# Differential scores as two matmuls a block, sums in the outputs' bank, and a new order of small steps between the latent heads

**Trace summary.** The page is one execution under the profiler, slowest core; times in us unless marked ns, Lnnn a source line. Parts: engine busy times, 40 slices in busy tenths (PEclk is TensorE's granted clock), DMA queues, the critical chain, the costliest instruction groups (busy, mean ns, idle before and its releaser), DMA issues.

```text
span 1267.0 us, 16841 instructions
## 1 busy us (share of the span) xinstructions
PE 1243.5 (98%) x6244; PEld 1053.1 (83%) x6244; DVE 566.4 (45%) x975; ACT 592.4 (47%) x979; POOL 550.4 (43%) x283
## 2 busy tenths in 40 slices
PE   9999989999999999999989999999999999999999
PEld 8899878788888888888878888887888888888887
DVE  8756687642221022221288888886322210122210
ACT  5779776543322122233377788884433221222320
POOL 4577821364454344456332222223644453344542
PEclk9999999999999999999999999999999999999999
DMA  6221111223232223332221112111323332232331
GB/s 212 86 67 51 50 34 34 63 84 117 99 123 94 68 98 99 106 114 80 67 68 50 58 58 66 50 50 34 116 100 99 102 108 89 84 99 94 114 116 41
DMA packets 29349, 105.95 MB, mean 84 GB/s; under 512 B 3376, under 2 KB 3888, under 8 KB 29296
## 3 DMA queue, kind: packets, MB, share of 16 engines
q1 hardware_dynamic: 29152, 105.20, 25.3%
q10 hardware_dynamic: 144, 0.02, 0.0%
HBM read 103.11 MB, written 2.10 MB: 83 GB/s over the span
## 4 chain that ended last, share of the span: by engine, by line
PE 85%; DVE 8%; ACT 3%; issue 2%; POOL 1%; DMA 0%; SPq 0%; POOLq 0%; ACTq 0%
PE bank L348 23%; PE bank L349 23%; PE bank L352 23%; PE bank L1534 3%; PE bank L1565 2%; PE bank L1481 1%; PE bank L1386 1%; PE bank L374 1%; PE bank L1388 1%; PE bank L1387 1%; DVE cs_lo L1509 1%; PE bank L1058 1%; ACT pn L1106 1%; PE bank L969 1%; PE bank L971 1%
## 5 line engine op out<-in xcount | busy, mean ns | idle before, releaser
L337 POOL TENSOR_TENSOR w_lo<-wraw,w_hi 128x1024 fp32r<-128x1024 f32 (+4 forms) x180 | 456.7, 2538 | 653.7 <-ACT w_hi L325 653.6
L348 PE MATMUL bank<-h_hi,w_hi 128*128 128x512 f32 x896 | 350.9, 392 | 0.1
L349 PE MATMUL bank<-h_lo,w_hi 128*128 128x512 f32 x896 | 349.0, 389 | 0.0
L325 ACT ACTIVATE w_hi<-wraw 128x1024 fp32r<-128x1024 f32 (+4 forms) x180 | 198.2, 1102 | 243.5 <-DVE x L673 125.6
L352 PE MATMUL bank<-h_hi,w_lo 128*128 128x512 f32 x896 | 221.8, 389 | 0.0
L348 PEld LDWEIGHTS bank<-h_hi,w_hi 128*128 128x128 f32 x896 | 168.2, 188 | 36.2 <-issue 1.1
L352 PEld LDWEIGHTS bank<-h_hi,w_lo 128*128 128x128 f32 x896 | 168.2, 188 | 34.9
L349 PEld LDWEIGHTS bank<-h_lo,w_hi 128*128 128x128 f32 x896 | 168.3, 188 | 34.3
L348 PE MATMUL bank<-f_hi,w_hi 128*128 128x512 f32 x352 | 136.9, 389 | 0.0
L349 PE MATMUL bank<-f_lo,w_hi 128*128 128x512 f32 x352 | 136.9, 389 | 0.0
L636 ACT ACTIVATE f_hi<-fa 128x512 f32 (+1 forms) x44 | 27.8, 632 | 217.2 <-DVE fa L662 217.2
(11 more groups left out here) (285 smaller groups left out, 1985.4 us busy)
## 6 DMA issues: line engine op xcount, KB each, us to landing
wraw<-in_w_in SPq DMA_DIRECT2D x120, 512.0 KB, 3.3
wraw<-in_w_down SPq DMA_DIRECT2D x32, 704.0 KB, 4.1
wraw<-in_w_ab SPq DMA_DIRECT2D x20, 512.0 KB, 3.4
x<-in_xt SPq DMA_DIRECT2D x8, 256.0 KB, 6.7
out<-x SPq DMA_DIRECT2D x8, 256.0 KB, 2.0
wraw<-in_w_ab SPq DMA_DIRECT2D x4, 416.0 KB, 6.8
wraw<-in_w_ab SPq DMA_DIRECT2D x2, 384.0 KB, 3.2
wraw<-in_w_ab SPq DMA_DIRECT2D x2, 256.0 KB, 2.8
```

What stands on the lines that cost most here:

```text
L325: nc.scalar.activation(whi[:, s, at:at + width], wraw[:, s, at:at + width], ACT.Copy).then_inc(S("w_hi"), 1)
L337: nc.gpsimd.tensor_tensor(wlo[:, s, at:at + width], wraw[:, s, at:at + width], whi[:, s, at:at + width], ALU.subtract).then_inc(S("w_lo"), 1)
L348: nc.tensor.matmul(out_bank, w, src_hi[kt], start=(kt == 0), stop=False)
L349: nc.tensor.matmul(out_bank, w, src_lo[kt], start=False, stop=False)
```

**Old kernel.**

| what | us |
|---|---|
| median of 3 runs | 1268.74 (1267.94 to 1269.54) |
| the profiled execution's own time | 1269.42 |
| its span in the trace | 1267.0 |
| PE busy in the span | 1243.5 (98%) |
| DVE, ACT, POOL busy | 566.4, 592.4, 550.4 |
| the four differential heads, roughly | 162 to 232 on the trace's clock |

**Reference program.**

```python
def differential_attention(q1, q2, k1, k2, v, lam, scale):
    def block(lo, hi):
        mask = chunk_causal_mask(lo, hi)          # by chunks of 64 frames
        s1 = jnp.einsum('bqhd,bkhd->bhqk', q1[:, lo:hi], k1[:, :hi]).astype(jnp.float32) * scale
        s2 = jnp.einsum('bqhd,bkhd->bhqk', q2[:, lo:hi], k2[:, :hi]).astype(jnp.float32) * scale
        p = masked_softmax(s1, mask) - lam * masked_softmax(s2, mask)
        return jnp.einsum('bhqk,bkhd->bqhd', p.astype(v.dtype), v[:, :hi])
    return sweep_query_blocks(block, q1.shape[1])
...
    out_a = differential_attention(a_q[:, :, :, 0], a_q[:, :, :, 1], a_k[:, :, :, 0], a_k[:, :, :, 1],
                                   a_v, lam, A_QK_DIM ** -0.5)
    out_a = rms_norm(out_a, a_out_norm) * (1.0 - lam_0)
...
    out_b = latent_attention(q_nope, q_rope, k_nope, k_rope, b_v, (B_NOPE_DIM + B_ROPE_DIM) ** -0.5)
    mixed = jnp.concatenate([out_a.reshape(B, S, A_HEADS * A_V_DIM),
                             out_b.reshape(B, S, B_HEADS * B_V_DIM)], axis=-1)
    return mixed @ w_out
```

**Modification.** The differential scores take two matmuls a block where they took three and a mask. The 128 rows of the contraction are filled: one pair of operands (aq1, ak1) has the high and the low part of the queries over each other, against the high part of the keys twice; the other (aq2, ak2) has the queries' high part against the keys' low part, and, in its last 32 rows, the chunk mask that the latent heads already use. Two copies on ACT for each head (a_dup_act) make the second halves, the keys are copied and subtracted for each half by itself, and POOL fills the fixed rows once (a_rows_pool). The last block's scores go into banks of their own, the sum and the spread of a head's output go into the bank of the values, and all four blocks' scores stand in a row in front of them. Low parts of the outputs of three differential heads move from DVE to POOL. Between the latent heads small steps of ACT and DVE change places; in the last latent head the split of a weight chunk and one copy move to the first differential head. At the start of the latent heads POOL makes the low part of a weight chunk ahead of the head pair's preparation, and two projection blocks go ahead of the first transposes on PE.

```diff
-    cmask, _ = place("cmask", [P, 2, 256], F32R)
+    cursor[0] += 4 * 2 * 256
...
-    (bqhi, bqlo), _ = pair("bq", [P, SEQ])
-    (bkhi, bklo), _ = pair("bk", [P, SEQ])
+    aq2, _ = place("aq2", [P, 2, SEQ], F32R)
+    ak2, _ = place("ak2", [P, 2, SEQ], F32R)
+    bqhi, bqlo, bkhi, bklo = aq2[:, 0, :], aq2[:, 1, :], ak2[:, 0, :], ak2[:, 1, :]
...
-    (akhi, aklo), end = pair("ak", [P, SEQ], at=bq0)
-    (aqhi, aqlo), end = pair("aq", [P, 2, SEQ], at=end)
-    assert end <= bq0 + 4 * (4 * SEQ + 4 * NB * A_DIM + 4 * NB * B_ROPE)
+    aq1, end = place("aq1", [P, 2, SEQ], F32R, at=bq0 + 4 * 4 * SEQ)
+    ak1, end = place("ak1", [P, 2, SEQ], F32R, at=end)
...
     def a_score_of(b, j):
         if b < 2:
             return bank[b][:, 256 * j:256 * j + 256]
-        return bank[(2, 6)[j]][:, 0:384] if b == 2 else bank[j][:]
+        return bank[(2, 6)[j]][:, 0:384] if b == 2 else bank[(TRQ, TRK)[j]][:]
 
     def a_scores_pe(pe, u, b):
         if b == 0:
             pe.wait_ge(*at_a("qlo", 2 * u + 2))
-            pe.wait_ge(*at_a("klo", u + 1))
+            pe.wait_ge(*at_a("klo", 2 * u + 2))
+            pe.wait_ge(S("a_dup"), 2 * u + 2)
             if u == 0:
-                pe.wait_ge(S("a_zero"), 4)
+                pe.wait_ge(S("a_rows"), 4)
                 pe.wait_ge(S("h_plo"), 3 * B_HEADS)
...
-            if b == 3:
-                pe.wait_ge(*at_a("e", 8 * u + 2 * j + 2))
             o = a_score_of(b, j)
-            for n, (a, c) in enumerate(((aqhi, akhi), (aqhi, aklo), (aqlo, akhi))):
-                nc.tensor.matmul(o, a[:, j, b * P:(b + 1) * P], c[:, 0:w], start=(n == 0), stop=False,
-                                 skip_group_check=True)
-            last = nc.tensor.matmul(o[:, w - 256:w], ident_r[:], cmask[:, 0 if b == 0 else 1, :], start=False,
-                                    stop=True, skip_group_check=True)
+            for n, (a, c) in enumerate(((aq1, ak1), (aq2, ak2))):
+                last = nc.tensor.matmul(o, a[:, j, b * P:(b + 1) * P], c[:, j, 0:w], start=(n == 0), stop=(n == 1),
...
-            nc.scalar.activation(aqhi[r, j, :], bank[TRQ][r, :], ACT.Copy).then_inc(S("h_qhi"), 1)
+            nc.scalar.activation(aq1[0:A_DIM, j, :], bank[TRQ][r, :], ACT.Copy).then_inc(S("h_qhi"), 1)
         act.wait_ge(*at_a("kt", u + 1))
-        nc.scalar.activation(akhi[:], bank[TRK][:], ACT.Copy).then_inc(S("h_khi"), 1)
+        for j in range(2):
+            r = slice(64 * j, 64 * j + 64)
+            nc.scalar.activation(ak1[0:A_DIM, j, :], bank[TRK][r, :], ACT.Copy).then_inc(S("h_khi"), 1)
+
+    def a_dup_act(act, u):
+        act.wait_ge(*at_a("qhi", 2 * u + 2))
+        nc.scalar.activation(aq2[0:A_DIM, :, :], aq1[0:A_DIM, :, :], ACT.Copy).then_inc(S("a_dup"), 1)
+        act.wait_ge(*at_a("khi", 2 * u + 2))
+        nc.scalar.activation(ak1[A_DIM:P, :, :], ak1[0:A_DIM, :, :], ACT.Copy).then_inc(S("a_dup"), 1)
 
     def a_qk_dve(dve, u):
         for j in range(2):
             dve.wait_ge(*at_a("qhi", 2 * u + j + 1))
             r = slice(64 * j, 64 * j + 64)
-            nc.vector.tensor_tensor(aqlo[r, j, :], bank[TRQ][r, :], aqhi[r, j, :], ALU.subtract).then_inc(S("h_qlo"), 1)
-        dve.wait_ge(*at_a("khi", u + 1))
-        nc.vector.tensor_tensor(aklo[:], bank[TRK][:], akhi[:], ALU.subtract).then_inc(S("h_klo"), 1)
-
-    def a_zero_pool(pool):
+            nc.vector.tensor_tensor(aq1[A_DIM:P, j, :], bank[TRQ][r, :], aq1[0:A_DIM, j, :],
+                                    ALU.subtract).then_inc(S("h_qlo"), 1)
+        for j in range(2):
+            dve.wait_ge(*at_a("khi", 2 * u + j + 1))
+            r = slice(64 * j, 64 * j + 64)
+            nc.vector.tensor_tensor(ak2[0:A_DIM, j, :], bank[TRK][r, :], ak1[0:A_DIM, j, :],
+                                    ALU.subtract).then_inc(S("h_klo"), 1)
+
+    def a_rows_pool(pool):
 
         pool.wait_ge(S("h_s"), 3 * B_HEADS)
         pool.wait_ge(S("pj_add"), 4)
         pool.wait_ge(S("w_lo"), 14 + B_HEADS - 1)
-        for n, t in enumerate((aqhi, aqlo)):
-            nc.gpsimd.memset(t[64:128, 0, :].bitcast(F32), 0.0).then_inc(S("a_zero"), 1)
-            pool.wait_ge(S("a_zero"), 2 * n + 1)
-            nc.gpsimd.memset(t[0:64, 1, :].bitcast(F32), 0.0).then_inc(S("a_zero"), 1)
-            pool.wait_ge(S("a_zero"), 2 * n + 2)
+        for n, t in enumerate((aq2, ak2)):
+            nc.gpsimd.memset(t[A_DIM:M0, :, :].bitcast(F32), 0.0).then_inc(S("a_rows"), 1)
+            pool.wait_ge(S("a_rows"), 2 * n + 1)
+            nc.gpsimd.tensor_copy(t[M0:P, 1, :], t[M0:P, 0, :]).then_inc(S("a_rows"), 1)
+            pool.wait_ge(S("a_rows"), 2 * n + 2)
...
         pe.wait_ge(S("a_osq"), u + 1)
-        if u < A_HEADS - 1:
-            pe.wait_ge(*at_a("klo", u + 2))
-        rs_sum_pe([(osq, P)], M["ones"][:, 0:1], 1, TRK)
+        pe.wait_ge(S("a_og"), u + 1)
+        rs_sum_pe([(osq, P)], M["ones"][:, 0:1], 1, OUT if u < A_HEADS - 1 else TRK)
...
     def a_ospread_pe(pe, u):
-        if u < A_HEADS - 1:
-            pe.wait_ge(*at_a("qlo", 2 * u + 4))
-        rs_spread_pe(pe, f"o{u}", TRQ)
+        rs_spread_pe(pe, f"o{u}", OUT if u < A_HEADS - 1 else TRQ)
...
+    def a_mlo_pool(pool, u):
+        pool.wait_ge(*at_a("mhi", u + 1))
+        nc.gpsimd.tensor_tensor(mlo[:, u, :], on[:], mhi[:, u, :], ALU.subtract).then_inc(S("h_mlo"), 1)
...
+            if u == 0 and e == 0:
+                pe.wait_ge(S("h_mlo"), B_HEADS - 2)
+                pe.wait_ge(S("va_lo"), 2 * NB)
+            else:
+                pe.wait_ge(S("ob_x"), 2 * u + e)
+        if u == 0 and e == 0 and tiles[-1] == 3:
             pe.wait_ge(S("h_mlo"), B_HEADS)
...
             rs_newton_pool(pool, "b0", 48, Z_B[0])
+            lo(11)
             b_pair_pool(pool, 0)
-            lo(11)
             rs_newton_pool(pool, "b1", 48, Z_B[1])
...
                 if u == B_HEADS - 1:
-                    a_zero_pool(pool)
+                    a_rows_pool(pool)
...
-                if u in (1, 3, 5):
-                    rs_act(act, {1: "q0", 3: "k0", 5: "k1"}[u], 16)
+                if u in (1, 3, 5, 6):
+                    rs_act(act, {1: "q0", 3: "k0", 5: "k1", 6: "q1"}[u], 16)
                 if u < B_HEADS - 1:
                     b_qk_act(act, u + 1)
                 else:
                     a_qk_act(act, 0)
                 for c in range(3):
                     b_pt_act(act, u, c)
-                if u:
+                if 0 < u < B_HEADS - 1:
                     b_mhi_act(act, u - 1)
-                hi_static(act, 14 + u)
-                if u == 6:
-                    rs_act(act, "q1", 16)
+                if u < B_HEADS - 1:
+                    hi_static(act, 14 + u)
                 if u in (1, 3):
                     qk_act(act, 2 + u // 2, 0)
                     qk_act(act, 2 + u // 2, 1)
+                if u == B_HEADS - 1:
+                    a_dup_act(act, 0)
                 if u in (5, 7):
                     va_act(act, 2 + u // 2, 0)
                     va_act(act, 2 + u // 2, 1)
             b_lower_act(act, B_HEADS - 1)
+            b_mhi_act(act, B_HEADS - 2)
 
 
             for u in range(A_HEADS):
                 if u:
                     a_osq_act(act, u - 1)
                 a_exp_act(act, u, 0)
+                a_exp_act(act, u, 1)
+                if u == 0:
+                    b_mhi_act(act, B_HEADS - 1)
+                    hi_static(act, 14 + B_HEADS - 1)
+                a_exp_act(act, u, 2)
                 if u:
                     rs_act(act, f"o{u - 1}", NB)
-                if u == 0:
-                    b_mhi_act(act, B_HEADS - 1)
-                a_exp_act(act, u, 1)
-                a_exp_act(act, u, 2)
                 a_exp_act(act, u, 3)
                 if u:
                     a_mhi_act(act, u - 1)
                 a_l0_act(act, u)
+                for c in range(3):
+                    a_pt_act(act, u, c)
                 if u < A_HEADS - 1:
                     a_qk_act(act, u + 1)
-                for c in range(3):
-                    a_pt_act(act, u, c)
+                    a_dup_act(act, u + 1)
                 hi_static(act, 22 + u)
...
-                if u in (1, 3, 5):
-                    qk_mean_dve(dve, {1: 0, 3: 2, 5: 3}[u])
                 b_inv_dve(dve, u, 0)
                 for c in range(1, 3):
                     b_inv_dve(dve, u, c)
+                if u >= 2:
+                    b_mlo_dve(dve, u - 2)
+                if u in (1, 3, 5, 6):
+                    qk_mean_dve(dve, {1: 0, 3: 2, 5: 3, 6: 1}[u])
                 if u < B_HEADS - 1:
                     b_qk_dve(dve, u + 1)
                 else:
                     a_qk_dve(dve, 0)
                 for c in range(3):
                     b_pt_dve(dve, u, c)
-                if u:
-                    b_mlo_dve(dve, u - 1)
-                if u == 6:
-                    qk_mean_dve(dve, 1)
                 if u in (1, 3):
                     qk_sum_dve(dve, 2 + u // 2, 0)
```

(103 more changed lines are left out.)

**Effect.** Change in run time: +0.65%.

The changed kernel takes 1276.47 us (median, 1275.77 to 1278.13), the one before in the same comparison 1268.54 us. The ratio is 1.0065, 95% interval 1.0053 to 1.0077: 7.9 us slower, where 9.8 us of gain were forecast.

What follows compares the result with a forecast made beforehand. TensorE was taken to bound the kernel (98% busy), if ScalarE and VectorE keep up inside a head. Gains of 6.3 (differential heads) + 2.5 (latent start) + 1.0 (seam) = 9.8 us gave 1259 us, range 1254 to 1265.

Steps and rivals of the forecast that it cites:

- Less work for TensorE, 2.3 us in each of four heads: Differential heads: 16 matmuls (4864 columns) fewer per head take 2.3 us of TensorE's work from each, 9.1 in all.
- A head of 16.1 us, by ScalarE's time and 1.9 us of its waits: Differential heads: ScalarE's 11.5 us, 2.7 of added copies and 1.9 of waits make 16.1 against 17.4.
- the gain for five heads (three, a first and a last): Differential heads: three gain 1.3 us each, the first and last some 1.2 each, 6.3 in all.
- The last head, forecast 1.2 us shorter: Last differential head: some 1.2 us shorter, part of the 6.3 us for the differential heads.
- The doublings hold back the scores: Rival, differential heads: three heads 1.1 us longer each, first head's clock drop 1.6, about 1273 us; slower by over 0.2%: 0.04.
- the rival's sum: Differential head: after transposes at 191.3, ScalarE's 0.45 + 1.35 + 2.4 + 2.1 + 1.05 us end at 198.6, against 197.6.
- The start of the latent heads, 2.5 us: Start of latent heads: making the low weights earlier removes 2.5 of 3.7 us of waits and lower-clock cost.
- The idle time where the latent heads end, 1 us less: Seam of the two kinds of heads: TensorE's idle 2.5 us shrinks by about 1 as ScalarE's weight split leaves.
- The first differential head, -1.2 us: First differential head: some 1.2 us shorter, part of the 6.3 us for the differential heads.
- a clock drop there: First differential head, in the rival only: its wait for the late mixed parts adds a clock drop of 1.6 us.

**Why the prediction was wrong.**

**What decided it.** The change made the kernel 7.9 us slower (1276.47 against 1268.54) because it moved small VectorE operations and long GpSimd operations into the same moments. An operation of 2 columns that needs 0.16 us took 1.81 to 1.84 us in each of differential heads 1 to 3, one of 16 columns that needs 0.18 where nothing meets it took 2.25 us in two latent heads, and each ended with the GpSimd operation that ran beside it. With these meetings taken away (the low parts that GpSimd makes of five weight chunks around the differential heads cut to 48 of 1024 columns, two VectorE steps of the latent heads put back, one scaling on GpSimd moved ahead of its wait) the kernel took 1265.20 us, 11.2 us less by the distances from the kernel before, with the new matmuls and the doublings all still in it. The forecast had no term for it. It would have missed without the meetings too: that kernel, which even leaves out work, is 3.3 us faster than the one before, not 9.8.

**Less work for TensorE, 2.3 us in each of four heads: right in two of them.** Its busy time fell from 16.8 to 14.5 us in heads 1 and 2. In heads 0 and 3 as many matmuls went, but it was busy 15.3 us (14.9 before) and 15.8 us (15.8 before), at a granted clock of 0.84 and 0.83 where it had been 1.00.

**A head of 16.1 us, by ScalarE's time and 1.9 us of its waits: wrong, and the step that failed.** Heads 1 and 2 measured 18.2 us, against 17.4 before. The sum added ScalarE's work and took every other duration from the old trace. But ScalarE's split of the weights, which now has the query and key copies and the doublings between it and the copies of the probabilities, began 5.7 us behind the start of those copies and not 1.2, and let GpSimd start its 2.4 us subtraction as the next scores began; VectorE's negated maxima stood until it ended, and all exponentials with them. With those subtractions cut to 48 columns heads 1 and 2 took 16.5 us and the kernel 5.6 us less: without the meeting the sum for such a head was 0.4 us off. The sum also counted the gain for five heads (three, a first and a last) where there are four, an error of 1.3 us. The last head, forecast 1.2 us shorter, took 19.7 us against 17.4, and 17.3 with the subtractions cut; a part of it ran at the lower clock in both.

**The doublings hold back the scores: a rival of the wrong size.** It was the strongest way to slower, at 1.1 us a head, about 1273 us, and slower had a chance of 0.04. TensorE did wait for them, 0.7 us a head, and with both the subtractions and the doublings cut heads fell only from 16.5 to 15.8 us, 2.9 us in all. The path to slower ran through them, but by the delay of the weight split, which the rival's sum had seen and not followed to GpSimd.

**The start of the latent heads, 2.5 us: right.** The scores came 2.9 us earlier, and the granted clock from 64 to 68 us was 1.00 where it had been 0.60.

**The latent heads themselves: a missing term.** Nothing was forecast for their new order. Heads 0 to 6 lost 4.5 us. The root's mean went behind the reciprocals, where it met GpSimd's rotation of queries and keys (2.25 us twice and 1.23 once), with ScalarE's root and the key copies waiting on it; the low part of an output, moved ahead of it, met GpSimd too (1.17 us for 0.69). With these two steps back at their places in the order the kernel took 1273.10 us, 3.6 us less.

**The idle time where the latent heads end, 1 us less: right in direction, for another reason.** It was to shrink because a weight split of ScalarE leaves this place. The last latent head gained 2.4 us, and TensorE's idle 2.5 us is gone. But in the trace before that split stood behind the idle time (160.7 us; TensorE idled up to 157.4). What held the head's exponentials was a mean of 16 columns on VectorE that stood 2.24 us beside a GpSimd subtraction, and the low part before it, 2.27 us; ScalarE waited 4.0 us for them. The new order has this mean one head earlier. So the change also took one costly meeting apart, and the forecast did not know of it: this gain is luck. It is read from the traces, and no run isolates it.

**The first differential head, -1.2 us: wrong, it took 3.7 us more (21.4 against 17.7).** Of these, 2.8 lie ahead of the transposes of its probabilities, which began 14.75 us behind the head's start and not 11.95. TensorE waited 1.2 us for VectorE there, and two small VectorE operations, stretched by 1.0 and 1.6 us beside GpSimd, are nearly the whole delay. The other 0.9 lie behind, 0.7 of it the wait of the next scores for the doublings. TensorE, done with its shorter scores, also stood 3.9 us for the latent heads' last low parts and then ran 12 matmuls at a granted clock of 0.50, in 5.2 us where they had taken 2.8. In the changed kernel that cost nothing more, since it had to wait for VectorE afterwards anyway. With the meetings gone the head took 19.3 us, and this wait with the lower clock did hold it, by about 0.6 us. The forecast named a clock drop there, but only in the rival, and priced it at 1.6 us.

Letting three quarters of those matmuls go ahead gained nothing (1277.47 us), nor did it once the meetings were gone (1264.83 against 1265.20). The clock fell all the same, some us later, under the transposes, and the head got longer in both traces (22.7 for 21.4 us, 20.2 for 19.3). What the head would take with no clock drop, and with the steps that were moved into it kept out, stays open. These stretches are read from one profiled execution of each kernel.

**What to carry to other kernels.**

A new order is not costed by adding durations from the old trace: for each long GpSimd operation, ask when its releaser now comes, and what VectorE does at that moment. In these traces small operations with two SBUF operands stood until the GpSimd operation beside them ended (1.83 us for 0.16), while those with an operand in PSUM kept their time, so a GpSimd pass belongs beside VectorE's work out of the banks. When a matmul stage is made shorter, look at what ended last beside it; TensorE's saved time may become one wait, and a lower clock behind it (3.9 us, then 0.50).

**What the runs showed that I had not expected.**

- An operation of 2 columns per partition was stretched more than eleven times, 0.16 to 1.83 us, and it counts as VectorE busy time. The profile shows no wait for it; only a duration that does not fit its shape.
- The kernel before lost time in the same way: 4.0 us of ScalarE's wait at its last latent head came from two VectorE operations beside GpSimd, and they can be found in its trace by durations that do not fit their shapes.
- Which stretch runs at the lower clock moves with small shifts. In the last differential head the granted clock was 0.83, 0.90, 0.90 and 1.00 in four of these kernels, and the head took 19.7, 17.3, 17.3 and 15.8 us, though in the last three it had the same work. Each is one execution.
